# Branch A's past keys: low parts stacked along the contraction, and transposes from 64 partitions

**Profiler page.** One profiled execution on the slowest core, in us unless ns is written; L12 is line 12 of the kernel. 1 busy time (PEld: TensorE's weight loads), 2 busy tenths in 40 slices (PEclk: granted clock), 3 DMA queues, 4 the chain that ended last, 5 costly groups with the idle time before them and its releaser, 6 DMA issues.

```text
span 1812.1 us, 24165 instructions
## 1 busy us (share of the span) xinstructions
PE 1796.8 (99%) x8417; PEld 1494.7 (82%) x8417; DVE 1359.5 (75%) x2178; ACT 903.0 (50%) x1504; POOL 244.3 (13%) x312
## 2 busy tenths in 40 slices
PE   9999999999999999999999999999999999999997
PEld 7888888888888888888888888888888888888885
DVE  5777774887787876566678877778788788757778
ACT  5663332554465555344445545455555666335543
POOL 1111110100222221001000101101111100003222
PEclk9999999999999999999999999999999999999998
DMA  9576776960765655365467867868696978738997
GB/s 331 182 211 163 193 200 207 257 232 22 218 195 160 179 132 152 100 161 163 115 190 189 258 121 228 214 147 244 131 285 147 309 259 297 263 125 201 254 224 174
DMA packets 249735, 354.97 MB, mean 196 GB/s; under 512 B 14576, under 2 KB 141616, under 8 KB 246064
## 3 DMA queue, kind: packets, MB, share of 16 engines
q0 software_dynamic: 71152, 152.50, 34.8%
q1 hardware_dynamic: 178352, 200.83, 34.7%
q10 hardware_dynamic: 144, 0.52, 0.1%
HBM read 303.30 MB, written 97.11 MB: 221 GB/s over the span
## 4 chain that ended last, share of the span: by engine, by line
PE 98%; DVE 1%; DMA 0%; issue 0%; ACT 0%; POOL 0%; DVEq 0%; POOLq 0%; SPq 0%; ACTq 0%
PE acc L717 10%; PE acc L719 10%; PE acc L718 10%; PE scores L908 6%; PE scores L910 6%; PE scores L912 6%; PE acc L908 3%; PE acc L910 3%; PE acc L912 3%; PE transposed L742 3%; PE attended L908 2%; PE attended L910 2%; PE attended L912 2%; PE scores L1129 2%; PE scores L1131 2%; PE scores L1133 1%
## 5 line engine op out<-in xcount | busy, mean ns | idle before, releaser
L1376 ACT ACTIVATE piece_split<-w 128x512 fp32r<-128x512 f32 x448 | 282.5, 632 | 289.2 <-PE scores L912 105.3
L1993 DVE TENSOR_TENSOR piece_split<-w,piece_split 128x512 fp32r<-128x512 f32 x448 | 309.2, 691 | 105.4 <-ACT piece_split L1376 95.5
L1847 DVE TENSOR_TENSOR w_lo<-raw_weights,w_hi 128x1024 fp32r<-128x1024 f32 x205 | 249.3, 1221 | 140.9 <-ACT w_hi L1271 139.6
L717 PE MATMUL acc<-h_hi,w_lo 128*128 128x512 f32 x800 | 319.3, 399 | 0.0
L719 PE MATMUL acc<-h_hi,w_hi 128*128 128x512 f32 x800 | 312.4, 390 | 0.0
L718 PE MATMUL acc<-h_lo,w_hi 128*128 128x512 f32 x800 | 311.6, 390 | 0.0
L1271 ACT ACTIVATE w_hi<-raw_weights 128x1024 fp32r<-128x1024 f32 x205 | 216.6, 1059 | 129.3 <-PE acc L719 27.4
L719 PEld LDWEIGHTS acc<-h_hi,w_hi 128*128 128x128 f32 x800 | 150.1, 188 | 32.3
L717 PEld LDWEIGHTS acc<-h_hi,w_lo 128*128 128x128 f32 x800 | 150.4, 188 | 29.9 <-issue 1.8
L718 PEld LDWEIGHTS acc<-h_lo,w_hi 128*128 128x128 f32 x800 | 150.6, 188 | 28.5
L908 PE MATMUL scores<-piece_split,h_lo 128*128 128x512 f32 x384 | 149.7, 390 | 0.0
(11 more groups left out here) (488 smaller groups left out, 3695.5 us busy)
## 6 DMA issues: line engine op xcount, KB each, us to landing
w<-in_w_in SPq DMA_DIRECT2D x128, 512.0 KB, 9.0
raw_weights<-in_w_in SPq DMA_DIRECT2D x102, 512.0 KB, 4.0
anch_weight_sums_scratch<-in_w_branch POOLq DMA_DIRECT2D x24, 1024.0 KB, 10.2
raw_weights<-in_w_branch SPq DMA_DIRECT2D x40, 512.0 KB, 5.5
raw_weights<-in_w_mem_kv SPq DMA_DIRECT2D x32, 512.0 KB, 5.0
raw_weights<-anch_weight_sums_scratch SPq DMA_DIRECT2D x32, 512.0 KB, 6.0
gate_scratch<-in_b_gate POOLq DMA_DIRECT2D x12, 1024.0 KB, 11.9
gate<-gate_scratch POOLq DMA_DIRECT2D x12, 1024.0 KB, 8.9
```

The lines of the kernel that those rows point to most:

```text
L717: pe.matmul(bank_out, wl, hi[:, k, :], start=first, stop=False)
L1376: act.activation(p_split[:, n % RING, 0, :], sources[p][:, k, :], ACT.Copy).then_inc(pc_hi, 1)
L1847: dve.tensor_tensor(w_lo[:, slot, :], raw[:, slot, :], w_hi[:, slot, :].bitcast(F32), ALU.subtract).then_inc(lo_ready, 1)
L1993: dve.tensor_tensor(p_split[:, n % RING, 1, :], sources[p][:, k, :], p_split[:, n % RING, 0, :].bitcast(F32), ALU.subtract).then_inc(pc_lo, 1)
```

**Timings so far.**

| what | value |
|---|---|
| median of 3 runs | 1813.98 us (1813.91 to 1814.76) |
| the profiled execution's own time, its span | 1814.06 us, 1812.1 us |
| TensorE (PE) busy, weight loads (PEld) busy | 1796.8 us (99%), 1494.7 us (82%) |
| DVE busy, ACT busy | 1359.5 us (75%), 903.0 us (50%) |
| stretch 745 to 950 us: PE, DVE, ACT busy | 205.00, 137.37, 92.27 us |
| granted TensorE clock | 0.997 of full |
| DVE, low part of turned probabilities (32 times) | median 548 ns |
| ACT, high part of turned probabilities (32 times) | median 492 ns |
| ACT idle before its first copy of branch A's queries | 4.32 us |

**Computes.**

```python
def swa_sink_attention(q, k, v, sinks, rel_table):
    qc = q.reshape(bn, nc, CHUNK, HKV_A, G_A, HD_A)
    kwin = chunk_windows(k)          # the chunk before and the chunk itself
    vwin = chunk_windows(v)
    sc = jnp.einsum('bcqhgd,bckhd->bchgqk', qc, kwin).astype(jnp.float32) * (HD_A ** -0.5)
    sc = sc + bias
    ...
    m = jnp.maximum(jnp.max(sc, axis=-1, keepdims=True), sink)
    p = jnp.exp(sc - m)
    p = p / (jnp.sum(p, axis=-1, keepdims=True) + jnp.exp(sink - m))
    o = jnp.einsum('bchgqk,bckhd->bcqhgd', p.astype(v.dtype), vwin)
    return o.reshape(bn, s, A_Q)
```

**Patch.** Past probabilities are transposed from 64 partitions (the first chunk's queries) instead of 128, with a 64 x 64 identity. The turned high part then fills 128 columns, its upper 64 partitions the 64 past keys. DVE writes their low part over the zeros in the lower 64 partitions of the same tile, in a second subtraction. The past values are copied once by ACT (eight copies) to both halves of the partitions, so that one matmul over 128 partitions sums the high and the low part; the matmul for the low part alone goes.

```diff
@@ -346,7 +346,11 @@
     a_vt = at(R2 + 26624, "a_v_transposed", [P, SEQ], F32)
     a_out = at(R2 + 26624, "a_gated", [P, SEQ], F32)
     a_pth = at(BR_HI, "a_probs_t_hi", [P, TT, 3 * P], F32R)
-    a_ptl = at(BR_HI + 6144, "a_probs_t_lo", [P, TT, 3 * P], F32R)
+    a_ptl = at(BR_HI + 6144, "a_probs_t_lo", [P, TT, 2 * P], F32R)
+    a_past_v0 = at(BR_HI + 10240, "a_past_v0", [P, TT - 1, 2, 64], F32R)
+    a_past_v1 = [at(o, f"a_past_v1_{t}", [P, 2, 64], F32R)
+                 for t, o in enumerate((BR_HI + 1024, BR_HI + 11776, R2 + 28672))]
+    a_past_v = ([a_past_v0[:, t, :, :] for t in range(TT - 1)], [v[:, :, :] for v in a_past_v1])
     a_part = at(BR_HI + 12288, "a_attended_v_lo", [64, 2, SEQ], F32)
 
 
@@ -471,7 +475,7 @@
         a_biased = sem("a_bias_used")
         a_pt_hi = sem("a_probs_t_hi_ready")
         a_v_hi = sem("a_v_hi_ready")
-        a_padded = sem("a_probs_padded")
+        past_ready = sem("a_past_padded_and_values")
         a_part_ready = sem("a_attended_v_lo_ready")
         a_summed = sem("a_heads_summed")
         bias_loaded = sem("a_bias_loaded")
@@ -1057,15 +1061,21 @@
 
             def a_turn_stage(i, t):
 
-                tiles = [(hh * P, a_p[:, t, hh, P:2 * P]) for hh in range(2)]
+                f = FILL_A + t - 4
+                pe.wait_ge(a_probs, t + 1 - 4 + 4 * i)
+                pe.wait_ge(copied, f - 1 + 4 * i)
+                for hh in range(2):
+                    last = pe.transpose(tp[f % 2][:, hh * P:(hh + 1) * P], a_p[:, t, hh, P:2 * P], ident[:, :])
                 if t:
-                    tiles += [((4 + hh) * 64, a_p[:, t, hh, 0:P]) for hh in range(2)]
-                pe.wait_ge(a_probs, t + 1 - 4 + 4 * i)
-                fill(FILL_A + t - 4, i, 4, tiles)
+                    for hh in range(2):
+                        last = pe.transpose(tp[f % 2][:, (4 + hh) * 64:(5 + hh) * 64], a_p[0:64, t, hh, 0:P],
+                                            ident[0:64, 0:64])
+                last.then_inc(filled, 1)
 
             def a_values_stage(i, g):
 
                 pe.wait_ge(copied, FILL_A + 4 * i)
+                pe.wait_ge(past_ready, 9)
                 for t in range(TT):
                     bank = (ob, sc[2])[t // 2][:, t % 2 * 2 * P:(t % 2 + 1) * 2 * P]
                     before = bank.rearrange("p (h q) -> p h q", h=2)[:, :, 0:64]
@@ -1073,11 +1083,10 @@
                     pe.matmul(bank, own_v, a_pth[:, t, 0:2 * P], start=True, stop=False)
                     last = pe.matmul(bank, own_v, a_ptl[:, t, 0:2 * P], start=False, stop=t == 0)
                     if t:
-                        past_v = a_v[:, t - 1, g, :, :].rearrange("p x d -> p (x d)")
-                        for part in (a_pth, a_ptl):
-                            last = pe.matmul(before, past_v,
-                                             part[:, t, 2 * P:3 * P].rearrange("p (h q) -> p h q", h=2),
-                                             start=False, stop=part is a_ptl)
+                        past_v = a_past_v[g][t - 1].rearrange("p x d -> p (x d)")
+                        last = pe.matmul(before, past_v,
+                                         a_pth[:, t, 2 * P:3 * P].rearrange("p (h q) -> p h q", h=2),
+                                         start=False, stop=True)
                 last.then_inc(a_o, 1)
 
             def a_end():
@@ -1097,7 +1106,7 @@
                 for s in range(4):
                     chunk(CH_A + s, 4, i, JOB_A + s // 2, 2, s % 2, 2, h_hi, h_lo, SEQ, hooks.get(s))
 
-            pe.wait_ge(a_padded, 1)
+            pe.wait_ge(past_ready, 1)
             a_pass(0, 0, None)
             with pe.Fori(1, PAIRS // 2) as i:
                 a_pass(i, 0, 0)
@@ -1602,6 +1611,17 @@
             for s in range(2):
                 split_hi(CH_AV + s)
 
+            def past_values():
+
+                act.wait_ge(copied, FILL_KV + 1)
+                act.wait_ge(br_stored, 16 * (HC + PAIRS))
+                for half in (slice(0, 64), slice(64, P)):
+                    act.activation(a_past_v0[half, :, :, :], a_v[64:P, 0:TT - 1, 0, :, :], ACT.Copy)\
+                        .then_inc(past_ready, 1)
+                    for t in range(TT - 1):
+                        act.activation(a_past_v1[t][half, :, :], a_v[64:P, t, 1, :, :], ACT.Copy)\
+                            .then_inc(past_ready, 1)
+
             def a_pass(i, first, at_end=None):
                 for s in range(4):
                     if s == 0 and first:
@@ -1619,6 +1639,8 @@
                         a_probs_hi(i, (0, 1))
                     if s == 1 and not first:
                         a_probs_hi(i, (2, 3))
+                    if s == 2 and first:
+                        past_values()
                     if s == 2:
                         if not first:
                             a_parts(i)
@@ -2339,7 +2361,7 @@
                 b_pass(i)
             b_pass(PAIRS - 1, True)
 
-            dve.memset(a_p[:, :, :, 0:64], 0.0).then_inc(a_padded, 1)
+            dve.memset(a_p[:, :, :, 0:64], 0.0).then_inc(past_ready, 1)
             for s in range(2):
                 split_lo(CH_AV + s)
 
@@ -2349,10 +2371,13 @@
 
                 for t in tiles:
                     f = FILL_A + t - 4
-                    n = 3 * P if t else 2 * P
                     dve.wait_ge(a_pt_hi, t + 1 - 4 + 4 * i)
-                    dve.tensor_tensor(a_ptl[:, t, 0:n], tp[f % 2][:, 0:n], a_pth[:, t, 0:n].bitcast(F32),
-                                      ALU.subtract).then_inc(copied, 1)
+                    last = dve.tensor_tensor(a_ptl[:, t, :], tp[f % 2][:, 0:2 * P],
+                                             a_pth[:, t, 0:2 * P].bitcast(F32), ALU.subtract)
+                    if t:
+                        last = dve.tensor_tensor(a_pth[0:64, t, 2 * P:3 * P], tp[f % 2][64:P, 2 * P:3 * P],
+                                                 a_pth[64:P, t, 2 * P:3 * P].bitcast(F32), ALU.subtract)
+                    last.then_inc(copied, 1)
 
             def a_probs_stage(i, steps):
 
```

**Effect.** About level: a run takes 0.18% more time than it did.

The changed kernel takes 1817.92 us (median of 15 runs, 1816.45 to 1819.13), the kernel before 1814.45 us in the same comparison (15 runs, 1812.91 to 1816.17). The ratio is 1.0018, with a 95% interval of 1.0012 to 1.0025: slower by 0.18%, some 3.3 us.

What follows compares the result with a forecast made beforehand. The prediction took TensorE, busy in 99% of the span, as the bound. Its terms, 7 - 2.7 - 1, gave some 3 us slower; it stated 1816.5 us, range 1810.0 to 1821.0.

Steps and rivals of the forecast that it cites:

- visits to the 64-row tile: Transpose hooks: going into and out of the 64-row tile costs 0.3 us together, three times per pair, 24 in all: 7 us.
- matmuls removed: Values stage: three past low-part matmuls fewer per head pair, 24 in all, each saving 0.112 us: about 2.7 us.
- halved columns: Transpose hooks: 48 transposes with half the columns save 0.02 us each, 1 us; little if weight loads set their pitch.
- added work of DVE and ACT: Extra DVE subtraction and ACT's one-time copies stay hidden, since both engines have idle time there; no time added.
- slower case: Every change of tile drains TensorE in full, 0.45 us in and out, transposes gain nothing: 8 us more, 1822 us.
- semaphore waits: Scores: part of the gap belongs to their semaphore waits and the tile is free, putting the time near 1810 us.
- the loads set this pitch: Values stage: weight loads seem to set the matmul pitch, 0.112 us each whether a matmul has 256 columns or 128.

**Why the prediction was right.**

The prediction was 1816.5 us, within 1810.0 to 1821.0 us, and the kernel took 1817.92 us: slower by 0.18% (0.12 to 0.25%), against the 0.14% of the forecast. Its sum had four terms: visits to the 64-row tile at 7 us, less 2.7 us for matmuls removed and 1 us for halved columns, with the added work of DVE and ACT at nothing. That is 3.3 us; the stated time is 2.5 us over the kernel before, a shading that it doesn't explain.

**The main cause.** The change puts 64-row transposes among full-height (128-row) matmuls, and TensorE, which is busy all through this stretch, pays at each visit, that is for going over to the 64-row tile and back. Each of the eight passes has two hooks, groups of transposes between projection matmuls: six transposes in the first, two of them over past keys, and eight in the second, four of them over past keys. The table has the second hook, read to the start of the second projection matmul behind it, and one pass, read from the projection matmul behind one values stage to that behind the next (mean of six):

| kernel | visits in the second hook | second hook, us | one pass, us |
|---|---|---|---|
| before | 0 | 1.11 | 26.65 |
| stacked low parts, all transposes at full height | 0 | 1.12 | 26.30 |
| changed, but all full-height ones first, then all 64-row ones | 1 | 1.26 | 26.75 |
| as changed | 2 | 1.55 | 27.02 |
| changed, but the two kinds in turn | 4 | 2.13 | 27.88 |
| before, with the past transposes alone moved to 64 rows | 2 | 1.54 | 27.37 |

From one visit to two and from two to four, each visit adds 0.29 us, with the same transposes made. The passes agree: moving the past transposes to 64 rows adds 0.72 us to a pass, with the low parts stacked or not (26.30 to 27.02, 26.65 to 27.37), and stacking takes 0.35 us off. The change as a whole adds 0.37 us to a pass and 3.0 us to eight. The first of the six passes goes from 764.20 us in the kernel before and from 764.76 us in the changed one to these lines, the first of the kernel before, the second of the changed one:

```profile
790.86 0.45 PE L717 MATMUL acc<-h_hi,w_lo 128*128 128x512 f32 x1
```

```profile
791.78 0.44 PE L721 MATMUL acc<-h_hi,w_lo 128*128 128x512 f32 x1
```

The whole times say the same: with the transposes alone moved to 64 partitions, the kernel took 1820.94 us against 1814.32 us of before, ratio 1.0035 (1.0021 to 1.0049).

The Trainium skill, "TensorEngine Tiling (Array Packing)", section Key Properties, says that changing the tiling mode drains TensorE. The trace agrees as far as it can show: at each change of height the weight load and its matmul start together (both at 756.31 and both at 756.57 us), where with full-height transposes in the same place the load starts 0.11 us earlier (756.03 against 756.14 us).

A visit also changes the columns, from 128 to 64. That this is not what costs is argued from the values stage, where all matmuls are at full height: there the columns go from 256 to 128 and back, and the 128-column matmul and the next take 0.24 us together (763.99 to 764.23 us), the usual pitch. No run changed the height with the columns kept.

**The visits, sized from the scores stage.** The prediction put 0.3 us on going in and out of the tile, from the gaps around the scores, the only 64-row matmuls of the kernel before. The runs gave 0.29 us for a visit added to a hook. The first visit of a hook has to be parted from what its narrow transposes give back, and the two hooks allow it. Against full height, the first hook lost 0.24 us with one visit and two narrow transposes (1.13 against 0.89 us); the second, with one visit and four narrow transposes, lost 0.14 us (1.26 against 1.12 us). The two more narrow ones gave back 0.10 us, 0.05 us each, and so the first visit comes to 0.34 us. This is an estimate, from rows read to 0.01 us. The change makes 16 first and 8 further visits: 16 x 0.34 + 8 x 0.29 = 7.8 us, against the 7 us of the forecast. Its slower case, 1822 us, took 0.45 us for a change of tile, a price that no row gives.

Part of the gap at the scores could have been semaphore waits, and then the time would have been near 1810 us. The profile names no such wait: the idle time of the weight loads before the scores is put down to issue, not to a semaphore. This line is from the kernel before:

```profile
742.50 0.68 PEld L1051 LDWEIGHTS scores<-a_k,a_q 64*128 64x128 f32 x9 [0.35 <-issue]
```

And where the transposes go in turn, TensorE goes over and back with no semaphore between them and pays 0.29 us all the same.

**The matmuls removed.** The prediction took 0.112 us for each, the mean pitch of the values stage whatever the columns, and 2.7 us in all. The stage went from 1.57 to 1.24 us for three matmuls fewer, 0.11 us each and 2.6 us over the passes. With the low parts stacked and the transposes kept at full height, the kernel took 1812.02 us against 1814.32 us, ratio 0.9986 (0.9977 to 0.9995): by the ratio 2.5 us faster.

**The halved columns.** Here a term was mis-sized. The prediction gave 0.02 us per transpose, 1 us in all; by the estimate above it is 0.05 us each and 2.4 us over 48. This 1.4 us too little and the 0.8 us too little for the visits offset each other in part: the hooks together were forecast to lose 6 us and lost 0.25 + 0.44 = 0.69 us a pass, 5.5 us. That much of the closeness is luck.

**DVE and ACT.** The prediction had their added work hidden, and it is: the kernel with all of that work and full-height transposes is faster than before. ACT's copies of the past values, from 738.30 us, fall into a stretch in which it stood idle for 4.32 us before. After them it takes up branch A's queries at 740.73 us, and there it waited for TensorE:

```profile
740.73 0.60 ACT L1648 ACTIVATE a_q<-acc 128x512 f32<-128x512 f32 x1 [0.17 <-PE acc L723]
```

TensorE's first hook starts at 755.78 us, where it started at 755.62 us before; this is scatter between executions, since with the same copies and the transposes in turn it starts at 755.48 us.

The measured terms sum to 7.8 - 2.6 - 2.4 = 2.8 us, the passes show 3.0 us, and the comparison gives 0.0018 x 1814.45 = 3.3 us, with an interval of 2.2 to 4.5 us. The remainder is within the noise; single waits elsewhere differ by as much from one profile to the next (0.8 us for DVE's `out_piece_split` in that of the changed kernel, none in that of the kernel before). What stays open is why a weight load doesn't run ahead across a change of height, and whether that is the whole of the price of a visit; the runs show the price alone.

**What to carry to other kernels.**

On a saturated TensorE, a smaller tile height is not free because it moves fewer columns: count the changes of height in program order and price each at what a stage of that shape already pays in the trace. Here halving a transpose gave some 0.05 us and the first visit of a hook cost 0.34 us, so by this estimate about seven narrow transposes would have to share one visit before it pays. With four, a hook still lost 0.14 us; more were not run. A change of two parts can hide a gain: the stacking of the low parts alone made this kernel faster, and the shorter transposes, which it doesn't need, took more than that back.

**What was not expected of the hardware.**

Each added visit cost 0.29 us in all eight passes, whether the four narrow transposes of the second hook were split into two visits of two or into four of one (1.25 to 1.26 us with one visit, 1.54 to 1.55 us with two, 2.12 to 2.13 us with four).

Also, a matmul of 128 columns in the values stage was worth the mean pitch of 0.11 us when it was removed, as the 256-column ones are spaced (763.52, 763.63, 763.75 us). The matmul behind such a one starts only 0.06 us later, but the next then comes 0.18 us later (763.99, 764.05, 764.23 us), while the weight loads of that stage start every 0.11 to 0.12 us throughout (763.88, 764.00, 764.11 us). That fits the prediction's reading that the loads set this pitch; no run tested it.
